# Wider product operands in the two-column units of an fp32 encoder kernel

## The chip, the core and the metric

The kernel runs on one core of a Trainium2 chip. The metric is the device time of one execution in microseconds. TensorE multiplies 128x128 tiles, VectorE, ScalarE and GpSimd work element by element, and the queue of SyncE issues nearly all loads. In rows of the profile they are PE (PEld for its weight loads), DVE, ACT, POOL and SP.

## What is computed

Two residual layers, each with a mixer and a dense feed-forward block, on 256 tokens of width 2048, in fp32. The mixer of layer 0 (a convolution beside windowed attention) is not touched. The change concerns two places:

```python
def short_conv_mixer(h, w_in, conv_w, w_out):
    bg, cg, u = jnp.split(h @ w_in, 3, axis=-1)
    y = bg * causal_depthwise_conv(cg * u, conv_w)
    return y @ w_out

def swiglu_ffn(h, w_gate, w_up, w_down):
    return (jax.nn.silu(h @ w_gate) * (h @ w_up)) @ w_down
```

The inner width of the feed-forward block is 5632.

## The kernel before

An fp32 product is made of three matmuls: each operand is split into a high part and the remainder (the low part), and high x high, high x low and low x high are added in PSUM. A weight tile of 128 k rows and 512 columns is loaded raw, ScalarE copies it rounded into `w_hi` (L1253), VectorE subtracts that copy from the raw tile into `w_lo` (L1744; for every second slot of the plain jobs GpSimd does, L640), and TensorE streams both past the activations.

Where two products share their activations (gate and up in the feed-forward block, c and u in the short convolution), a *unit* makes 512 columns of both for 256 tokens, that is two token tiles. There are 26 units: 11 in each feed-forward block, in chunks of 3, 4 and 4, and 4 in the short convolution. Between the chunks stand plain jobs of the down projection, and behind each unit of the short convolution one plain job and the taps of a convolution on VectorE (L2354).

Of a unit's 16 k tiles, 6 are handled by a scheme that makes a 2x2 block product from 7 products instead of 8: the k tiles 0-2 are paired with 4-6, and the operands of the products are differences of raw blocks and of token tiles (`xS`). The other 10 k tiles are *rests*: plain operands of two k tiles for both token tiles. The 17 operands of a unit are called steps here and numbered from its start, o in the code. Steps 0, 1, 3, 5, 6, 9 and 12 are products (`PRODUCT_PLACES`), the others rests. The four raw blocks lie in `s_raw`, and VectorE overwrites places with differences (`remake`, L2170).

Each product goes into a PSUM bank of its own or is added into one; VectorE makes the sums of banks that the scheme asks for in `snap` (L2174), ScalarE copies one bank out first (L1608).

All engines run in an order written out by hand, with semaphores. `w_hi` and `w_lo` have 12 tiles. In units and behind them each operand takes three tiles (`SK`), so four operands are in the ring, and ScalarE's copy for an operand waits until the matmuls of the operand that held the tiles are through:

```python
if o in HELD_BEFORE:
    act.wait_ge(w_used, HELD_BEFORE[o] + 1)
nc.scalar.activation(w_hi[:, tiles_of(o), :], raw(o), ACT.Copy).then_inc(w_hi_ready, 1)
```

TensorE waits for the low part of a step ahead of its first matmul (`low_done`). Loads of plain operands go through a ring of four (`w_raw`); a load waits until the low part of the operand four back is made. Units that follow a norm (three of them) also wait for the last block of x, which is transposed and split inside the unit.

Of the kernel before, what the change touches and what calls it, by code (L numbers as in the profile page):

```python
# [30 lines left out]
F32 = mybir.dt.float32  # L31
# [27 lines left out]
class Plan:  # L59
# [3 lines left out]
    def __init__(self):  # L63
# [16 lines left out]
        self.place = SLOT_K  # L80

    def wider_places(self):
        self.place, self.next_tile = SK, 0

    def operand(self, loaded, on_pool):

        n = SLOT_K if self.place == SLOT_K else SK
        first = self.next_tile
        held = [h for h in self.holder[first:first + n] if h is not None]
# [14 lines left out]
    def unit(self, name):  # L104


        self.units[name] = (len(self.units), self.slots, list(self.pair_uses))
        for i in range(UNIT_OPS):
            self.operand(i not in PRODUCT_PLACES, False)
        self.pair_uses = [uses + 1 for uses in self.pair_uses]  # L110
# [26 lines left out]
def encoder_kernel(nc, x_in, w_in, w_out, sc_in, sc_out, w_gate, w_up, w_down, cols_in, tables_in, out):  # L137
# [22 lines left out]
    assert CHUNKS[-1][1] == NF and KD == 16 and SK == 3  # L160
# [66 lines left out]
    def plan_sums(norm):  # L227


        for t in range(TT):  # L230
            plan.group(("x", norm, 0, t), high=True, low=True)
# [13 lines left out]
    DOWN_PAIRS = (2, 1, 2, 0)  # L245
# [5 lines left out]
    plan.wider_places()  # L251

    def plan_ffn(layer):
        for ch, (u0, u1) in enumerate(CHUNKS):
            for i in range(u0, u1):
                plan.unit((layer, i))
                for t in range(TT):
                    plan.group(("y", layer, i, t), high=True)
# [10 lines left out]
    for j in range(NJ):  # L269
        plan.unit(("sc", j))  # L270
        plan.job(("bg", j), 1, KD)
# [9 lines left out]
    UNIT_BASE = [o0 for _, o0, _ in plan.units.values()]  # L281
    UNIT_OF = {o0 + i: o0 for _, o0, _ in plan.units.values() for i in range(UNIT_OPS)}
# [3 lines left out]
    with ExitStack() as ctx:  # L286
# [62 lines left out]
        with ExitStack() as late:  # L349
            s_raw = sb("s_raw", [P, 4, SK, NB], F32, late)  # L350
            xS_hi = sb("xS_hi", [P, SK, SK, P], F32R, late)
            xS_lo = sb("xS_lo", [P, SK, SK, P], F32R, late)
            snap = sb("snap", [P, 4, NB], F32, late)
# [3 lines left out]
        with ExitStack() as late:  # L357
            late.enter_context(nc.sbuf_tensor("s_raw_too", [P, 4, SK, NB], F32))
            late.enter_context(nc.sbuf_tensor("xS_too", [P, 2, SK, SK, P], F32))
            late.enter_context(nc.sbuf_tensor("snap_too", [P, 4, NB], F32))  # L360
# [59 lines left out]
        t_made = sem("t_made")  # L420
        snapped = sem("snapped")
        w_sum_ready = sem("w_sum_ready")
        u2_ready = sem("u2_ready")
        u3_ready = sem("u3_ready")
        gated_ready = sem("gated_ready")
# [72 lines left out]
        def _(sp):  # L498
# [61 lines left out]
            def unit(name, gates, ups):  # L560

                n, o, _ = UNIT[name]

                def block(place, view, k0):
                    sp.dma_start(s_raw[:, place, :, :], view[:, k0:k0 + SK, :]).then_inc(s_loaded[place], 16)

                def rest(o, view, q):
                    ka, kb = REST_K[q]
                    place_free(o)
                    load_slot(o, view[:, ka:kb + 1:kb - ka, :])  # L570

                if n:
                    sp.wait_ge(t_made, 4 * n)
                    low_done(sp, UNIT_BASE[n - 1] + 6)
                block(0, gates, 0)
                block(1, ups, 4)
                rest(o + 2, ups, 0)
                if n:
                    low_done(sp, UNIT_BASE[n - 1] + 9)
                block(2, ups, 0)  # L580
                rest(o + 4, ups, 1)
                if n:
                    low_done(sp, UNIT_BASE[n - 1] + 12)
                block(3, gates, 4)
                rest(o + 7, gates, 0)
                rest(o + 8, ups, 2)
                rest(o + 10, gates, 1)
                rest(o + 11, ups, 3)
                rest(o + 13, ups, 4)
                rest(o + 14, gates, 2)  # L590
                rest(o + 15, gates, 3)
                rest(o + 16, gates, 4)
# [123 lines left out]
        def _(pe):  # L716
# [77 lines left out]
            def product(o, bank, hi, lo, start, stop=True):  # L794
# [1686 lines left out]
```

## Time and profile before

| what | value |
|---|---|
| median of 3 runs | 2071.34 us (2070.91 to 2071.87) |
| span of the profiled execution | 2069.8 us |
| TensorE busy | 2056.7 us, 99% |
| VectorE busy | 1460.5 us, 71% |
| ScalarE busy | 1112.0 us, 54% |
| GpSimd busy | 472.8 us, 23% |
| moved by DMA | 394.24 MB, mean 190 GB/s |

The span runs from the first to the last instruction of one profiled execution; the runs' times hold what lies around it as well. A row of the timeline is a start, a duration, the engine, the line, the operation and its tiles; in brackets stand the idle time of the engine just before it and what ended that. The duration of a matmul is its latency. Consecutive matmuls overlap, so the distance of their starts is what one costs.

### The profile page before, as it was taken

The numbers are of one execution on the slowest core, as the hardware profiler recorded it, in microseconds if no ns is written. First come the engines' busy times: TensorE is split into PE (matmuls) and PEld (weight loads), VectorE is DVE, ScalarE is ACT, GpSimd is POOL, SyncE is SP. The second block draws the span as 40 slices with busy tenths as digits, with TensorE's granted clock in tenths as the row PEclk, the third lists the DMA queues.
The fourth block names the chain that finished last, engine by engine and source line by source line (L and its number), as shares of the span: only waits on it lengthen the run. The fifth ranks groups of instructions, "written<-read, shape, count | busy, mean of one in ns | idle before, by whom it ended". The sixth has DMA issues, their size and how long they took to land.

```text
span 2069.8 us, 24344 instructions
## 1 busy us (share of the span) xinstructions
PE 2056.7 (99%) x9598; PEld 1716.2 (83%) x9598; DVE 1460.5 (71%) x1460; ACT 1112.0 (54%) x1265; POOL 472.8 (23%) x260
## 2 busy tenths in 40 slices
PE   9999999999999999999999999999999999999999
PEld 8888788888888888888888888888888888888887
DVE  5788879836886368864776784488638983488832
ACT  6687656544555345544654554455445554455542
POOL 3777530041001410014111104400130003300033
PEclk9999999999999999999999999999999999999999
DMA  7534365556655566545566555565565555655555
GB/s 255 179 116 139 127 212 183 193 191 200 234 200 161 186 213 236 190 155 186 188 214 224 158 188 184 190 225 205 160 237 176 189 184 193 234 183 183 193 189 167
DMA packets 208466, 394.24 MB, mean 190 GB/s; under 512 B 11360, under 2 KB 21984, under 8 KB 208352
## 3 DMA queue, kind: packets, MB, share of 16 engines
q1 hardware_dynamic: 207776, 392.21, 57.2%
q8 instruction: 76, 1.25, 0.2%
q10 hardware_dynamic: 576, 0.47, 0.1%
q14 instruction: 38, 0.31, 0.0%
HBM read 390.54 MB, written 2.10 MB: 190 GB/s over the span
## 4 chain that ended last, share of the span: by engine, by line
PE 97%; DVE 2%; ACT 0%; issue 0%; POOL 0%; DVEq 0%; ACTq 0%; POOLq 0%
PE pair L734 13%; PE pair L736 13%; PE pair L735 13%; PE pair L815 11%; PE pair L817 11%; PE pair L816 11%; PE pair L800 6%; PE pair L802 6%; PE pair L801 6%; PE tbank L830 2%; PE pair L754 1%; PE pair L756 1%; PE pair L755 1%; PE pair L944 1%; DVE w_lo L1744 0%; PE pair L860 0%
## 5 line engine op out<-in xcount | busy, mean ns | idle before, releaser
L1253 ACT ACTIVATE w_hi<-w_raw 128x1024 fp32r<-128x1024 f32 x584 | 615.4, 1059 | 594.2 <-PE pair L736 288.3
L1744 DVE TENSOR_TENSOR w_lo<-w_raw,w_hi 128x1024 fp32r<-128x1024 f32 x425 | 541.5, 1276 | 371.8 <-ACT w_hi L1253 371.1
L640 POOL TENSOR_TENSOR w_lo<-w_raw,w_hi 128x1024 fp32r<-128x1024 f32 x159 | 389.7, 2452 | 1569.6 <-ACT w_hi L1253 1569.6
L815 PE MATMUL pair<-w_hi,xT_hi 128*128 128x512 f32 x1040 | 404.7, 389 | 0.4 <-DVE w_lo L1744 0.4
L817 PE MATMUL pair<-w_hi,xT_lo 128*128 128x512 f32 x1040 | 404.7, 389 | 0.0
L816 PE MATMUL pair<-w_lo,xT_hi 128*128 128x512 f32 x1040 | 404.6, 389 | 0.0
L1253 ACT ACTIVATE w_hi<-s_raw 128x1536 fp32r<-128x1536 f32 x182 | 270.9, 1488 | 183.3 <-PE pair L817 124.7
L1744 DVE TENSOR_TENSOR w_lo<-s_raw,w_hi 128x1536 fp32r<-128x1536 f32 x182 | 318.3, 1760 | 63.2 <-ACT w_hi L1253 63.0
L734 PE MATMUL pair<-w_hi,yT_hi 128*128 128x512 f32 x696 | 271.7, 390 | 0.0
L736 PE MATMUL pair<-w_hi,yT_lo 128*128 128x512 f32 x696 | 271.0, 389 | 0.0
L735 PE MATMUL pair<-w_lo,yT_hi 128*128 128x512 f32 x696 | 270.7, 389 | 0.0
L815 PEld LDWEIGHTS pair<-w_hi,xT_hi 128*128 128x128 f32 x1040 | 195.2, 188 | 41.3 <-DVE w_lo L1744 0.8
L817 PEld LDWEIGHTS pair<-w_hi,xT_lo 128*128 128x128 f32 x1040 | 195.2, 188 | 40.6
L816 PEld LDWEIGHTS pair<-w_lo,xT_hi 128*128 128x128 f32 x1040 | 195.2, 188 | 40.5
L2170 DVE TENSOR_TENSOR s_raw<-s_raw 128x1536 f32<-128x1536 f32 x104 | 182.1, 1751 | 0.0
L736 PEld LDWEIGHTS pair<-w_hi,yT_lo 128*128 128x128 f32 x696 | 130.6, 188 | 27.3
L735 PEld LDWEIGHTS pair<-w_lo,yT_hi 128*128 128x128 f32 x696 | 130.7, 188 | 26.9
L734 PEld LDWEIGHTS pair<-w_hi,yT_hi 128*128 128x128 f32 x696 | 130.7, 188 | 26.8
L2174 DVE TENSOR_TENSOR snap<-pair,snap 128x512 f32<-128x512 f32 x156 | 134.6, 863 | 24.9 <-PE pair L817 24.9
L800 PE MATMUL pair<-w_hi,xT_hi 128*128 128x512 f32 x312 | 123.6, 396 | 0.0
L802 PE MATMUL pair<-w_hi,xT_lo 128*128 128x512 f32 x312 | 121.8, 390 | 0.0
L801 PE MATMUL pair<-w_lo,xT_hi 128*128 128x512 f32 x312 | 121.3, 389 | 0.0
(203 smaller groups left out, 2565.4 us busy)
## 6 DMA issues: line engine op xcount, KB each, us to landing
w_raw<-in_w_down SPq DMA_DIRECT2D x176, 512.0 KB, 4.3
w_raw<-in_w_up SPq DMA_DIRECT2D x110, 512.0 KB, 5.8
w_raw<-in_w_gate SPq DMA_DIRECT2D x110, 512.0 KB, 4.0
w_raw<-in_sc_in SPq DMA_DIRECT2D x72, 512.0 KB, 4.2
s_raw<-in_w_gate SPq DMA_DIRECT2D x44, 768.0 KB, 8.0
s_raw<-in_w_up SPq DMA_DIRECT2D x44, 768.0 KB, 7.8
w_raw<-in_w_in SPq DMA_DIRECT2D x52, 512.0 KB, 4.3
w_raw<-in_w_out SPq DMA_DIRECT2D x32, 512.0 KB, 4.1
```

The lines of the kernel that those rows point to most:

```text
L640: nc.gpsimd.tensor_tensor(w_lo[at], raw(o), w_hi[at].bitcast(F32), ALU.subtract).then_inc(w_lo_pool, 1)
L734: nc.tensor.matmul(o, hi(k, t), w_hi[:, r + kk, :], start=first, stop=False)
L735: nc.tensor.matmul(o, hi(k, t), w_lo[:, r + kk, :], start=False, stop=False)
L736: mm = nc.tensor.matmul(o, lo(k, t), w_hi[:, r + kk, :], start=False, stop=end)
L800: nc.tensor.matmul(bank, hi[:, k, :], w_hi[:, r + k, :], start=(start and k == 0), stop=False)
L801: nc.tensor.matmul(bank, hi[:, k, :], w_lo[:, r + k, :], start=False, stop=False)
L802: mm = nc.tensor.matmul(bank, lo[:, k, :], w_hi[:, r + k, :], start=False, stop=(stop and k == SK - 1))
L815: nc.tensor.matmul(b, x_hi(k, t), w_hi[:, r + kk, :], start=(first[t] and kk == 0), stop=False)
L816: nc.tensor.matmul(b, x_hi(k, t), w_lo[:, r + kk, :], start=False, stop=False)
L817: mm = nc.tensor.matmul(b, x_lo(k, t), w_hi[:, r + kk, :], start=False, stop=end)
L1253: nc.scalar.activation(w_hi[:, tiles_of(o), :], raw(o), ACT.Copy).then_inc(w_hi_ready, 1)
L1744: nc.vector.tensor_tensor(w_lo[at], raw(o), w_hi[at].bitcast(F32), ALU.subtract).then_inc(w_lo_dve, 1)
```

## The change

The k tiles 0-3 are now paired with 4-7, so a product has four k tiles (`SK = 4`) and eight k tiles are left as four pairs of rests for each of the two products. A unit has 15 steps: 0, 1, 2, 5, 8, 9 and 12 are products, the others rests. Raw blocks and products take four tiles of the ring, rests and plain operands two.

```diff
-SK = 3
-UNIT_OPS = 17
-PRODUCT_PLACES = {0: 0, 1: 1, 3: 0, 5: 3, 6: 0, 9: 2, 12: 3}
-MADE = {3: 1, 6: 2, 9: 3, 12: 4}
-REST_K = ((3, 7), (8, 9), (10, 11), (12, 13), (14, 15))
+SK = 4
+UNIT_OPS = 15
+PRODUCT_PLACES = {0: 0, 1: 0, 2: 3, 5: 0, 8: 2, 9: 1, 12: 3}
+MADE = {1: 1, 5: 3, 8: 2, 12: 4}
+REST_K = ((8, 9), (10, 11), (12, 13), (14, 15))
...
-        n = SLOT_K if self.place == SLOT_K else SK
+        n = SLOT_K if loaded else SK
```

Sums of banks are made in PSUM. A product that is needed in a second sum is copied by ScalarE into that sum's bank ahead of the next product (`seed_gate`, `seed_up`), and two partial sums are copied into `mixed` (`snapshot`); silu reads PSUM. One sum of two banks is left on VectorE (`up_sums`). Gates alternate between two pairs of banks from unit to unit.

```diff
-                bank_sum(snap[:, 0:2, :], banks[0][:, :, :], snap[:, 0:2, :]).then_inc(pair_read[0], 1)
...
-            def snapshot(n, o):
+            def seed_gate(o, g):
                 act.wait_ge(w_used, o + 1)
...
+                nc.scalar.activation(pairs[g][0][:, :], pairs[g][1][:, :], ACT.Copy).then_inc(seeded, 1)
+            def seed_up(o):
+                act.wait_ge(w_used, o + 2)
+                nc.scalar.activation(pairs[1][1][:, :], pairs[1][0][:, :], ACT.Copy).then_inc(seeded, 1)
+            def snapshot(t, used, g):
+                act.wait_ge(w_used, used)
+                nc.scalar.activation(mixed[:, t, :], pairs[g][1][:, :], ACT.Copy).then_inc(snapped, 1)
```

TensorE's order in a unit; the second wait is for a seed, the third and fourth for snapshots:

```diff
+                product(o, gate1, xT_hi[:, 0:SK, tok(0)], xT_lo[:, 0:SK, tok(0)], True)
...
+                product(o + 1, up0, xT_hi[:, 0:SK, tok(1)], xT_lo[:, 0:SK, tok(1)], True)
+                pe.wait_ge(seeded, 2 * n + 1)
+                product(o + 2, gate0, xT_hi[:, SK:2 * SK, tok(0)], xT_lo[:, SK:2 * SK, tok(0)])
...
+                pe.wait_ge(seeded, 2 * n + 2)
+                rest(o + 3, 0, 1)
+                rest(o + 4, 1, 1)
...
+                product(o + 5, gate1, xS_hi[:, 0, :, :], xS_lo[:, 0, :, :])
+                rest(o + 6, 2, 1)
+                rest(o + 7, 3, 1)
+                pe.wait_ge(snapped, 2 * n + 1)
+                product(o + 8, gate1, xS_hi[:, 1, :, :], xS_lo[:, 1, :, :])
+                product(o + 9, up0, xS_hi[:, 2, :, :], xS_lo[:, 2, :, :])
+                pe.wait_ge(snapped, 2 * n + 2)
+                rest(o + 10, 0, g)
+                rest(o + 11, 1, g)
+                product(o + 12, gate1, xT_hi[:, SK:2 * SK, tok(1)], xT_lo[:, SK:2 * SK, tok(1)])
+                rest(o + 13, 2, g)
+                rest(o + 14, 3, g)
```

The raw blocks are loaded one behind another, each once its place was last read in the unit before (steps 5, 8, 9 and 12):

```diff
+                block(0, gates, 0, 5)
+                block(2, ups, 0, 8)
+                block(1, ups, SK, 9)
+                block(3, gates, SK, 12)
+                rest(o + 3, ups, 0)
...
```

VectorE's order is written anew. In a unit that follows a unit, its start stood like this before, from the sum of the last unit's up banks to the multiplication with the last unit's gates (two raw low parts, one difference, then a rest):

```order
L2174 TENSOR_TENSOR snap<-pair,snap 128x1024
L1744 TENSOR_TENSOR w_lo<-s_raw,w_hi 128x1536 x2
L2170 TENSOR_TENSOR s_raw<-s_raw 128x1536
L1744 TENSOR_TENSOR w_lo<-w_raw,w_hi 128x1024
L2174 TENSOR_TENSOR snap<-pair,snap 128x1024
L1744 TENSOR_TENSOR w_lo<-s_raw,w_hi 128x1536
L2194 TENSOR_TENSOR mixed<-snap,gated 128x1024
```

Now the same stretch, with the last rest of the unit before behind the sum:

```order
L2184 TENSOR_TENSOR mixed<-pair,mixed 128x1024
L1751 TENSOR_TENSOR w_lo<-w_raw,w_hi 128x1024
L1751 TENSOR_TENSOR w_lo<-s_raw,w_hi 128x2048
L2176 TENSOR_TENSOR s_raw<-s_raw 128x2048 x2
L1751 TENSOR_TENSOR w_lo<-s_raw,w_hi 128x2048
L2176 TENSOR_TENSOR s_raw<-s_raw 128x2048
L1751 TENSOR_TENSOR w_lo<-s_raw,w_hi 128x2048
L2192 TENSOR_TENSOR mixed<-mixed,gated 128x1024
```

The low parts of steps 0, 1 and 2 now have three differences between them; before, one difference stood ahead of the low part of step 2.

On the same engine, behind the taps of the short convolution, where the second unit of that layer begins, before:

```order
L2357 TENSOR_SCALAR scaled<-cT,cols 128x2x128 x4
L2354 SCALAR_TENSOR_TENSOR scaled<-cT,cols,scaled 128x2x128 x8
L1744 TENSOR_TENSOR w_lo<-s_raw,w_hi 128x1536 x2
L2170 TENSOR_TENSOR s_raw<-s_raw 128x1536
L1744 TENSOR_TENSOR w_lo<-w_raw,w_hi 128x1024
```

And now:

```order
L2332 TENSOR_SCALAR scaled<-cT,cols 128x2x128 x4
L2329 SCALAR_TENSOR_TENSOR scaled<-cT,cols,scaled 128x2x128 x8
L1751 TENSOR_TENSOR w_lo<-s_raw,w_hi 128x2048
L2176 TENSOR_TENSOR s_raw<-s_raw 128x2048 x2
L1751 TENSOR_TENSOR w_lo<-s_raw,w_hi 128x2048
L2176 TENSOR_TENSOR s_raw<-s_raw 128x2048
```

The taps keep their place; the row behind them is the one of the first pair.

## Rows read from the trace of the kernel before

**Rows 1.** The page: span, TensorE's busy time, and the chain that ended last.

```profile
span 2069.8 us, 24344 instructions
...
PE 2056.7 (99%) x9598; PEld 1716.2 (83%) x9598; DVE 1460.5 (71%) x1460; ACT 1112.0 (54%) x1265; POOL 472.8 (23%) x260
...
PE 97%; DVE 2%; ACT 0%; issue 0%; POOL 0%; DVEq 0%; ACTq 0%; POOLq 0%
```

**Rows 2.** Timeline of TensorE in a steady unit: start, duration, engine, line, tiles.

```profile
812.38 0.39 PE L800 MATMUL pair<-w_hi,xS_hi 128*128 128x512 f32 x1
...
814.42 0.39 PE L815 MATMUL pair<-w_hi,xT_hi 128*128 128x512 f32 x1
...
819.86 0.39 PE L800 MATMUL pair<-w_hi,xT_hi 128*128 128x512 f32 x1
```

**Rows 3.** Timeline of ScalarE there: high parts of two and three tiles.

```profile
820.12 1.06 ACT L1253 ACTIVATE w_hi<-w_raw 128x1024 fp32r<-128x1024 f32 x1 [1.66 <-PE pair L817]
...
827.60 1.49 ACT L1253 ACTIVATE w_hi<-s_raw 128x1536 fp32r<-128x1536 f32 x1 [0.95 <-PE pair L817]
```

**Rows 4.** Timeline of VectorE there: low parts and a difference.

```profile
829.12 1.76 DVE L1744 TENSOR_TENSOR w_lo<-s_raw,w_hi 128x1536 fp32r<-128x1536 f32 x1 [0.69 <-ACT w_hi L1253]
...
837.54 1.75 DVE L2170 TENSOR_TENSOR s_raw<-s_raw 128x1536 f32<-128x1536 f32 x1
839.21 1.22 DVE L1744 TENSOR_TENSOR w_lo<-w_raw,w_hi 128x1024 fp32r<-128x1024 f32 x1
840.35 3.42 DVE L1744 TENSOR_TENSOR w_lo<-s_raw,w_hi 128x1536 fp32r<-128x1536 f32 x2
```

**Rows 5.** Groups by line and shape: count, busy us, mean ns, idle before.

```profile
L1608 ACT ACTIVATE snap<-pair 128x512 f32<-128x512 f32 x26 | 15.5, 598 | 4.4 <-PE pair L802 2.9
```

**Rows 6.** Timeline of TensorE at the start of layer 0's first unit.

```profile
297.67 0.39 PE L800 MATMUL pair<-w_hi,xT_hi 128*128 128x512 f32 x1
...
300.04 0.47 PE L800 MATMUL pair<-w_hi,xS_hi 128*128 128x512 f32 x1 [0.17 <-DVE w_lo L1744]
...
302.75 0.50 PE L815 MATMUL pair<-w_hi,xT_hi 128*128 128x512 f32 x1 [0.43 <-DVE w_lo L1744]
...
305.61 1.04 PE L830 MATMUL tbank<-ident,xs 128*128 128x128 f32 x8
```

**Rows 7.** Timeline of VectorE ahead of that unit and in it.

```profile
290.59 2.75 DVE L1744 TENSOR_TENSOR w_lo<-s_raw,w_hi 128x1536 fp32r<-128x1536 f32 x1
...
294.64 1.29 DVE L1763 TENSOR_TENSOR xT_lo<-scaled,xT_hi 128x512 fp32r<-128x512 f32 x2
...
301.48 1.22 DVE L1744 TENSOR_TENSOR w_lo<-w_raw,w_hi 128x1024 fp32r<-128x1024 f32 x1
```

**Rows 8.** Timelines where the second and the third short-convolution unit begin.

```profile
1069.85 3.41 DVE L1744 TENSOR_TENSOR w_lo<-s_raw,w_hi 128x1536 fp32r<-128x1536 f32 x2
...
1073.43 0.39 PE L800 MATMUL pair<-w_hi,xT_hi 128*128 128x512 f32 x1
...
1133.98 3.42 DVE L1744 TENSOR_TENSOR w_lo<-s_raw,w_hi 128x1536 fp32r<-128x1536 f32 x2
...
1138.73 1.27 ACT L1620 ACTIVATE gated<-pair,rstd 128x512 f32<-128x512 f32 x2 [1.60 <-PE pair L736]
```

**Rows 9.** Timelines where the first short-convolution unit begins, behind a norm.

```profile
1001.50 1.47 ACT L1253 ACTIVATE w_hi<-s_raw 128x1536 fp32r<-128x1536 f32 x1
...
1008.34 0.39 PE L800 MATMUL pair<-w_hi,xT_hi 128*128 128x512 f32 x1
```

**Rows 10.** TensorE's two longest waits, and windows behind them (PEclk, DMA share, GB/s last).

```profile
201.84 0.47 PE L734 MATMUL pair<-w_hi,oT_hi 128*128 128x512 f32 x1 [1.99 <-DVE oT_lo L1821]
...
241.46 3.69 PE L1010 MATMUL tbank<-q_tok,ones 128*128 128x256 f32 x16 [1.63 <-ACT q_tok L1450]
...
202.00:204.00 2.00, 2.00 (x7) 1.61 (x7) 1.83 (x2) 1.22 (x2) 1.86 (x3) 0.72 0.25 54
204.00:210.00 6.00, 6.00 (x23) 4.82 (x22) 2.52 (x5) 1.79 (x2) 5.45 (x4) 0.81 0.64 196
...
241.40:245.00 3.60, 3.54 (x17) 3.16 (x18) 3.40 (x5) 2.65 (x4) 0.00 (x0) 1.00 0.15 50
```

More of the change, by code:

```diff
@@ L102, in operand, with unit @@
         self.slots += 1
-    def unit(self, name):
-        self.units[name] = (len(self.units), self.slots, list(self.pair_uses))
+    def unit(self, name, gates):
+        self.units[name] = (len(self.units), self.slots, list(self.pair_uses), gates)
         for i in range(UNIT_OPS):
             self.operand(i not in PRODUCT_PLACES, False)
-        self.pair_uses = [uses + 1 for uses in self.pair_uses]
+        self.pair_uses[gates] += 1
+        self.pair_uses[1] += 1
     def job(self, name, pair, k_tiles, adds=False, slot_k=SLOT_K, on_vector=False):
@@ L230, in plan_sums @@
         for t in range(TT):
-            plan.group(("x", norm, 0, t), high=True, low=True)
+            plan.group(("x", norm, 0, t), high=(t == 0), low=True)
         plan.split(("s3", norm))
@@ L255, in plan_ffn @@
             for i in range(u0, u1):
-                plan.unit((layer, i))
+                plan.unit((layer, i), 2 if i % 2 == 0 else 0)
                 for t in range(TT):
@@ L269, in encoder_kernel @@
     for j in range(NJ):
[L270 to L271 removed]
+        plan.unit(("sc", j), 0)
+        plan.job(("bg", j), 2, KD)
         for t in range(TT):
@@ L280, in encoder_kernel @@
     JOB, GROUP, HIGH, LOW, SLOTS = plan.jobs, plan.groups, plan.highs, plan.lows, plan.slots
-    UNIT_BASE = [o0 for _, o0, _ in plan.units.values()]
-    UNIT_OF = {o0 + i: o0 for _, o0, _ in plan.units.values() for i in range(UNIT_OPS)}
+    UNIT_BASE = [o0 for _, o0, _, _ in plan.units.values()]
+    UNIT_OF = {o0 + i: o0 for o0 in UNIT_BASE for i in range(UNIT_OPS)}
     TILE_AT, HELD_BEFORE = plan.tile_at, plan.before
@@ L792, in z_lo, with product @@
                 return zT_lo[:, k, tok(t)]
-            def product(o, bank, hi, lo, start, stop=True):
+            def product(o, bank, hi, lo, start=False):
                 r = TILE_AT[o]
@@ L813, in rest @@
                         b = pairs[pair][t][:, :]
-                        end = last[t] and kk == SLOT_K - 1
-                        nc.tensor.matmul(b, x_hi(k, t), w_hi[:, r + kk, :], start=(first[t] and kk == 0), stop=False)
-                        nc.tensor.matmul(b, x_hi(k, t), w_lo[:, r + kk, :], start=False, stop=False)
-                        mm = nc.tensor.matmul(b, x_lo(k, t), w_hi[:, r + kk, :], start=False, stop=end)
+                        nc.tensor.matmul(b, x_hi(k, t), w_hi[:, r + kk, :], start=False, stop=False,
+                                         skip_group_check=True)
+                        nc.tensor.matmul(b, x_hi(k, t), w_lo[:, r + kk, :], start=False, stop=False,
+                                         skip_group_check=True)
+                        mm = nc.tensor.matmul(b, x_lo(k, t), w_hi[:, r + kk, :], start=False, stop=(kk == SLOT_K - 1),
+                                              skip_group_check=True)
                 mm.then_inc(w_used, 1)
@@ L1104, in unit @@
                     x_transposes(norm, NJ - 1)
-                product(o + 3, e, xT_hi[:, 0:SK, tok(1)], xT_lo[:, 0:SK, tok(1)], True)
-                if norm is not None:
                     x_split(norm, 2)
-                rest(o + 4, 1, 1, (False, False))
+                pe.wait_ge(seeded, 2 * n + 2)
+                rest(o + 3, 0, 1)
+                rest(o + 4, 1, 1)
                 if before is not None:
```

250 lines of the change are left out of this document (94 added, 156 removed).

## The prediction

> **What bounds the kernel now.** I read the page first. TensorE is busy for 2056.7 of a span of 2069.8 us and the chain that ended last is 97% TensorE [rows 1]: the kernel is a queue of matmuls, and every other engine matters only where it delivers late. So the first price is that of one matmul. The list's mean of 0.39 us is its latency, not its cost: the timeline of TensorE in a unit shows nine matmuls of a product between 812.38 and 814.42 and 24 of two further steps up to 819.86 [rows 2], which is 0.2267 us from start to start. A step of 12 matmuls therefore takes 2.72 us.
>
> Next I read how an operand gets ready. When a step's matmuls are through, its tiles are free, ScalarE makes the high part, VectorE the low part, and TensorE may start. ScalarE's copy starts 0.26 us after the next step's first matmul (820.12 against 819.86) [rows 2, 3]; it takes 1.06 us for 1024 elements and 1.49 for 1536 [rows 3]; VectorE starts 0.03 us behind it (827.60 + 1.49, then 829.12) [rows 3, 4]. VectorE's own pace is read from starts, too: 837.54 to 839.21 is 1.67 us for 1536 elements, 839.21 to 840.35 is 1.14 us for 1024 [rows 4]. Each further tile of 512 costs VectorE 0.53 us and ScalarE 0.43.
>
> **What the change takes away.** A unit had 7 products of 3 tiles with 3 matmuls each and 10 rests of 12 matmuls: 63 + 120 = 183. It gets 7 products of 4 tiles and 8 rests: 84 + 96 = 180. There are 26 units (one snapshot each) [rows 5]; 78 matmuls x 0.2267 = 17.7 us, all on the path. This is the whole gain.
>
> **What it makes larger.** A made or raw operand grows from 1536 to 2048 elements. From the slopes, ScalarE's copy becomes 1.49 + 0.43 = 1.92 us, a VectorE operation 1.67 + 0.53 = 2.20 us from start to start, and the last of a row ends 1.76 + 0.54 = 2.30 us after its start.
>
> **What it moves.** In the old unit VectorE reached step 2 after two low parts and one difference. Now steps 0, 1 and 2 are all products, step 1's operand is made in the unit, and VectorE runs in one row: low 0, difference, difference, low 1, difference, low 2 (the first order fence). Low 0 can't be early: step 0's tiles were held by the step four back, step 11 of the unit before. I follow that chain from the start of step 12: release 0.26, copy 1.92, hand-over 0.04, five starts of 2.20 = 11.00, last operation 2.30, hand-over to TensorE 0.10 (301.48 + 1.22, then 302.75) [rows 6, 7]; together 15.62 us. TensorE has steps 12, 13, 14, 0 and 1 meanwhile, 13.60 us. It waits 2.02 us, about 0.35 ahead of step 1 and 1.67 ahead of step 2. A restart costs a little more: the step from 302.75 to 305.61 took 2.86, not 2.72 [rows 6], so 0.14. That is 2.16 us in each unit that follows a unit: two in the first chunk, three in each of the others, 16 in the two layers. 16 x 2.16 = +34.6 us.
>
> The four units that open the second and third chunks follow loaded operands of two tiles. There the ring holds six operands, step 0's tiles are free after the step five back, 2.72 us earlier, and the chain has 16.32 us for its 15.62: no wait.
>
> The three short-convolution units behind another one find VectorE in the convolution's taps. Its first low part starts at 1069.85, 3.58 ahead of the unit's start at 1073.43 [rows 8]; the fourth unit repeats this within 0.05. In the third it starts at 1133.98, some 4.5 ahead of the unit (1138.73 less 0.26) [rows 8]. From that start, low 2 is through after 11.00 + 2.30 + 0.10 = 13.40, and it is due 5.44 after the unit's start: late by 4.4, 3.5 and 4.4, with three restarts +12.7 us.
>
> Three units open on a new norm. In the first short-convolution unit ScalarE takes up the first block at 1001.50 [rows 9]; with 1.92 + 0.04 low 0 starts 4.88 ahead of 1008.34, and step 2 is late by 3.1, and about 0.4 later again, because the last block of x is now needed by step 6 instead of step 11. The first unit of layer 1 repeats these rows. In the first unit of layer 0 VectorE was slowed (2.75 us at 290.59) [rows 7]; that low part at 3.67 and the split behind it (2.67 us up to 295.93) end at 296.9, the five operations left take 4 x 2.20 + 2.30 + 0.10 = 11.2, and step 2 starts at 308.1 instead of 297.67 + 5.44 = 303.1: 5.0 late. The old waits of this unit, 1.0 us by the starts at 300.04 and 302.75 against nine matmuls each [rows 6], go. Together 3.5 + 3.5 + 4.0 + restarts 0.4 = +11.4 us. The square root of a norm then sits between VectorE's low 13 and low 14, ahead of the next unit's first copy: 0 to 1.2 us in two places, I take 0.6, +1.2.
>
> **What is hidden.** The sums on VectorE become two seeds and two snapshots on ScalarE per unit, against one snapshot. Copies from PSUM to PSUM are not in the trace; the nearest row is PSUM to SBUF, 0.60 us [rows 5]; I take that and bound it by 0 and 1.2. ScalarE comes to the seed for step 2 after the copies of steps 1 and 2 and two silus, near 3.7 us into the unit, so it is there by 4.3 (4.9 at the upper bound), and TensorE asks at 7.5: nothing on the path. Without that cover each seed would cost its 0.6. The blocks come as four loads of 1 MB behind one another on SP's queue. The last is issued once low 12 of the previous unit is through, and what is queued behind it are the next unit's rests, whose places were free before and which are needed 15 us later: nothing. VectorE's other work has room: 11 x 2.20 + 8 x 1.14 and some 3.5 us of sums and products are 37 us of a unit's 44, so it waits for step 0's copy and not the copy for it.
>
> The sum: -17.7 + 34.6 + 12.7 + 11.4 + 1.2 = +42.2, span 2112.0. The runs' median stands 1.5 us above the span (2071.34 against 2069.8), which I keep: **2113.5 us**.
>
> One place to weigh against the Trainium skill. The starts put VectorE's operations 2.20 us apart, with the last ending after 2.30 [rows 4]. "VectorE: DVE Perf Modes", section "The TRN2 errata", gives an fp32 tensor_tensor of 2048 elements 2291 ns. Taken as the distance between starts as well, that would add 5 x 0.09 us in each of 22 units, some 10 us, and the sum would be 2123. This case's starts lie closer than its durations, so I stay with them.
>
> **Rivals.** *The clock falls in the new waits.* After a wait of 1.99 us (at 201.84) the granted clock reads 0.72 for 2 us and 0.81 for 6, which is 0.56 + 1.14 = 1.7 us lost to the lower level, 1.2 instead of 2.4 GHz; after a wait of 1.63 us (at 241.46) it stays 1.00 [rows 10]. The waits here show as about 1.5 in the list (a matmul's latency hides 0.16), nearer to the second row. Only the short-convolution units and layer 0's first show 2 us or more, and there the wait ahead of step 2 swallows a slow step 1. If it fell in every unit as at 201.84, 22 x 1.7 = 37 us come on top: 2150 us.
>
> *The row of steady units fits after all.* If a release or hand-over in them were quicker than I read, or the ring let low 0 start earlier, the 16 steady units would lose 0 to 1 us: -17.7 + 25.3 + 0 to 16 gives 2079 to 2095. Against it: each term of the chain has a row, and they add up to 2 us too much, not to a tenth.
>
> *The other side: VectorE is quicker on wide operands.* The place is the row of six. At 1.80 us each instead of 2.20 the steady units lose nothing, the others 2 us less each, and the time is 2071.3 - 17.7 + 25.3 - 12 = 2067; from there down the change wins, to 2054 with no wait at all. The slope from 1024 to 1536 elements speaks against it: nothing in it falls off.
>
> *The change doesn't do what it says*: the same arithmetic with 78 fewer matmuls stands in the instruction lists, so only the time is open.
>
> **How the numbers follow.** The forecast, 2100 to 2126 (its 44 waits' hand-overs at +-0.2 us each, wide operations up to 0.09 longer), 0.64; the falling clock, 2126 to 2150, 0.14; the fit of the steady units, 2079 to 2095, 0.13; quick VectorE or no wait, 2054 to 2067, 0.09. The range leaves out the lower rival and the upper half of the clock's: 2079 to 2140. What a measurement here can tell from no change is about 0.2%, 4 us; faster by more has 0.08 (nearly all of the last case), within 0.02, slower 0.90.
>
> **What would show it.** Of the changed kernel: TensorE waits for VectorE's w_lo from s_raw, twice at the start of a unit, 1.5 to 2 us together in a steady one and 4 in a short-convolution one, some 50 us in all; the chain that ended last passes through VectorE for over a tenth of the span; low 0 starts 2.2 us after step 12's first matmul, and the six operations stand gapless; the units behind a chunk's end don't wait. I am wrong if VectorE's wide operations stand under 2 us apart, if TensorE waits for ScalarE's seeds or for a load, or if the granted clock falls in steady units.

## The result and the profile after

The changed kernel takes 2116.58 us (median of 4 runs) against 2071.61 for the kernel before, run beside it. The ratio is 1.0224, with a 95% interval of 1.0208 to 1.0239: 2% slower, where 2113.5 was predicted. The profiled execution has a span of 2114.0 us against 2069.8, so 44.2 us have to be found.

The page of the changed kernel, to be read beside [rows 1] (span, busy times, the chain that ended last):

```profile
span 2114.0 us, 23870 instructions
...
PE 2053.7 (97%) x9520; PEld 1700.0 (80%) x9520; DVE 1535.2 (73%) x1275; ACT 1153.3 (55%) x1288; POOL 489.3 (23%) x260
...
PE 80%; DVE 14%; issue 4%; ACT 3%; ACTq 0%; DVEq 0%; POOL 0%; POOLq 0%
```

TensorE has its 78 matmuls less, but the chain that was 97% TensorE now runs through VectorE for 14% of the span. TensorE's waits, by line and by what ended them (total us, times, longest), name the operand, and two places that are no units:

```profile
PE pair L791 <- DVE w_lo L1751: 44.5, 42, 2.7
PE pair L725 <- DVE w_lo L1751: 2.4, 1, 2.4
...
PE pair L725 <- POOL w_lo L631: 0.8, 1, 0.8
```

A steady unit on TensorE: its step 0, step 1 and step 2 (compare the matmuls 0.2267 us apart in [rows 2]):

```profile
628.09 0.39 PE L791 MATMUL pair<-w_hi,xT_hi 128*128 128x512 f32 x1
...
631.18 0.47 PE L791 MATMUL pair<-w_hi,xT_hi 128*128 128x512 f32 x1 [0.21 <-DVE w_lo L1751]
...
635.58 0.47 PE L791 MATMUL pair<-w_hi,xT_hi 128*128 128x512 f32 x1 [1.43 <-DVE w_lo L1751]
```

The row of six on VectorE ahead of that step 2, answering to [rows 4]:

```profile
622.14 2.29 DVE L1751 TENSOR_TENSOR w_lo<-s_raw,w_hi 128x2048 fp32r<-128x2048 f32 x1 [2.04 <-ACT w_hi L1251]
624.35 4.49 DVE L2176 TENSOR_TENSOR s_raw<-s_raw 128x2048 f32<-128x2048 f32 x2
628.75 2.28 DVE L1751 TENSOR_TENSOR w_lo<-s_raw,w_hi 128x2048 fp32r<-128x2048 f32 x1
630.95 2.29 DVE L2176 TENSOR_TENSOR s_raw<-s_raw 128x2048 f32<-128x2048 f32 x1
633.15 2.28 DVE L1751 TENSOR_TENSOR w_lo<-s_raw,w_hi 128x2048 fp32r<-128x2048 f32 x1
```

ScalarE there, answering to [rows 3]: the copy that starts the row, the next two copies, and the two seeds:

```profile
620.19 1.92 ACT L1251 ACTIVATE w_hi<-s_raw 128x2048 fp32r<-128x2048 f32 x1 [3.43 <-PE pair L811]
626.66 3.72 ACT L1251 ACTIVATE w_hi<-s_raw 128x2048 fp32r<-128x2048 f32 x2 [4.56 <-DVE s_raw L2176]
...
631.42 0.60 ACT L1601 ACTIVATE pair<-pair 128x512 f32<-128x512 f32 x1
...
634.19 0.58 ACT L1606 ACTIVATE pair<-pair 128x512 f32<-128x512 f32 x1 [0.24 <-PE pair L795]
```

VectorE idles 2.04 us until the copy is there (620.19 + 1.92, then 622.14), and then works without a gap: six operations 2.20 us apart. The last ends at 635.43, and TensorE, ready since 634.1, starts at 635.58. The seeds end at 632.0 and 634.8; TensorE asks for them at 635.58 and one step later.

Cutting the timelines of TensorE at the first matmul of each chunk, unit and job gives the stretches below, in us. The last four columns are experiments told of next.

| stretch | before | after | early release | third later | second later | last kernel |
|---|---|---|---|---|---|---|
| ahead of the first unit | 297.67 | 298.28 | 297.31 | 297.94 | 299.24 | 297.78 |
| layer 0, chunk of three units | 128.35 | 135.03 | 132.99 | 132.63 | 136.93 | 129.83 |
| layer 0, first chunk of four | 168.70 | 172.48 | 165.98 | 168.04 | 172.12 | 165.98 |
| first short-convolution unit | 42.41 | 45.20 | 45.16 | 47.75 | 47.25 | 41.75 |
| second | 42.41 | 46.24 | 46.23 | 44.54 | 46.10 | 41.86 |
| third | 42.40 | 45.27 | 45.27 | 43.62 | 45.16 | 41.89 |
| fourth | 42.41 | 46.28 | 46.29 | 46.22 | 46.15 | 41.88 |
| from there to the next unit | 113.43 | 116.19 | 116.17 | 116.22 | 116.17 | 113.44 |
| layer 1, chunk of three units | 127.22 | 132.94 | 130.87 | 132.02 | 134.72 | 125.53 |

The other three chunks of four repeat the third row within 0.1, and the jobs between are the same in all. Against before, the changed kernel loses 0.6 ahead of the units, 6.7 and 5.7 in the chunks of three, 3.8 in each of four chunks of four (15.0), 13.4 in the short-convolution units and 2.8 behind them: 44.2.

### The profile page after: what moved, and what is told of

Same layout as the page of the kernel before. It is cut to its first block, busy times and chain, and to the rows that moved or that the text cites. A ratio compares the mean times of both kernels' runs of the same rounds, so it can differ in the third digit from the quotient of the medians.

```text
span 2114.0 us, 23870 instructions
## 1 busy us (share of the span) xinstructions
PE 2053.7 (97%) x9520; PEld 1700.0 (80%) x9520; DVE 1535.2 (73%) x1275; ACT 1153.3 (55%) x1288; POOL 489.3 (23%) x260
## 4 chain that ended last, share of the span: by engine, by line
PE 80%; DVE 14%; issue 4%; ACT 3%; ACTq 0%; DVEq 0%; POOL 0%; POOLq 0%
PE pair L725 11%; PE pair L727 11%; PE pair L726 11%; PE pair L807 7%; PE pair L811 7%; PE pair L809 7%; DVE s_raw L2176 6%; DVE w_lo L1751 6%; PE pair L791 6%; PE pair L795 5%; PE pair L793 5%; PE tbank L825 2%; ACT w_hi L1251 2%; DVE scaled L2329 1%; PE pair L745 1%
## 5 line engine op out<-in xcount | busy, mean ns | idle before, releaser
L1251 ACT ACTIVATE w_hi<-w_raw 128x1024 fp32r<-128x1024 f32 x532 | 547.1, 1057 | 377.5 <-DMA w_raw<-in_w_down 108.0
L1751 DVE TENSOR_TENSOR w_lo<-s_raw,w_hi 128x2048 fp32r<-128x2048 f32 x182 | 417.6, 2294 | 148.4 <-ACT w_hi L1251 148.4
L1251 ACT ACTIVATE w_hi<-s_raw 128x2048 fp32r<-128x2048 f32 x182 | 345.7, 1911 | 225.5 <-DVE s_raw L2176 124.4
L807 PE MATMUL pair<-w_hi,xT_hi 128*128 128x512 f32 x832 | 324.2, 390 | 0.0
L811 PE MATMUL pair<-w_hi,xT_lo 128*128 128x512 f32 x832 | 323.9, 389 | 0.0
L809 PE MATMUL pair<-w_lo,xT_hi 128*128 128x512 f32 x832 | 323.7, 389 | 0.0
L2176 DVE TENSOR_TENSOR s_raw<-s_raw 128x2048 f32<-128x2048 f32 x104 | 235.5, 2285 | 0.0
L791 PE MATMUL pair<-w_hi,xT_hi 128*128 128x512 f32 x416 | 166.8, 401 | 44.5 <-DVE w_lo L1751 44.5
L807 PEld LDWEIGHTS pair<-w_hi,xT_hi 128*128 128x128 f32 x832 | 156.2, 188 | 33.1 <-issue 0.9
L811 PEld LDWEIGHTS pair<-w_hi,xT_lo 128*128 128x128 f32 x832 | 156.1, 188 | 32.6
L809 PEld LDWEIGHTS pair<-w_lo,xT_hi 128*128 128x128 f32 x832 | 156.2, 188 | 32.3
L795 PE MATMUL pair<-w_hi,xT_lo 128*128 128x512 f32 x416 | 163.5, 393 | 0.0
L793 PE MATMUL pair<-w_lo,xT_hi 128*128 128x512 f32 x416 | 163.5, 393 | 0.0
L791 PEld LDWEIGHTS pair<-w_hi,xT_hi 128*128 128x128 f32 x416 | 78.7, 189 | 76.8 <-ACT pair L1606 32.6
```

The lines of the kernel that those rows point to most:

```text
L791: nc.tensor.matmul(bank, hi[:, k, :], w_hi[:, r + k, :], start=(start and k == 0), stop=False, skip_group_check=True)
L793: nc.tensor.matmul(bank, hi[:, k, :], w_lo[:, r + k, :], start=False, stop=False, skip_group_check=True)
L807: nc.tensor.matmul(b, x_hi(k, t), w_hi[:, r + kk, :], start=False, stop=False, skip_group_check=True)
L809: nc.tensor.matmul(b, x_hi(k, t), w_lo[:, r + kk, :], start=False, stop=False, skip_group_check=True)
L811: mm = nc.tensor.matmul(b, x_lo(k, t), w_hi[:, r + kk, :], start=False, stop=(kk == SLOT_K - 1), skip_group_check=True)
L1751: nc.vector.tensor_tensor(w_lo[at], raw(o), w_hi[at].bitcast(F32), ALU.subtract).then_inc(w_lo_dve, 1)
```

## The experiments

The theory is that of the prediction: the row of six on VectorE starts when step 0's tiles are released and is 2 us too long, and every us taken off its start or its length comes off each unit that waits. Each run has one edit on the changed kernel unless said otherwise. The first five were executed once each. The kernel before alone spreads from 2070.2 to 2080.7 us over all its executions, so differences of a few us in their times say little; they are read from the stretches and timelines.

**Earlier release.** Step 12's product, whose four tiles step 0 of the next unit takes over, moves two steps forward. The two rests that stood there follow it, in the order of every engine, and step 0's tiles come free one step earlier.

```diff
-PRODUCT_PLACES = {0: 0, 1: 0, 2: 3, 5: 0, 8: 2, 9: 1, 12: 3}
+PRODUCT_PLACES = {0: 0, 1: 0, 2: 3, 5: 0, 8: 2, 9: 1, 10: 3}
...
-                rest(o + 10, 0, g)
-                rest(o + 11, 1, g)
-                product(o + 12, gate1, xT_hi[:, SK:2 * SK, tok(1)], xT_lo[:, SK:2 * SK, tok(1)])
+                product(o + 10, gate1, xT_hi[:, SK:2 * SK, tok(1)], xT_lo[:, SK:2 * SK, tok(1)])
+                rest(o + 11, 0, g)
+                rest(o + 12, 1, g)
```

> Only the order of three steps in a unit changes: the product of step 12 becomes step 10, and two rests move behind it. Matmuls, VectorE's row of six and all loads stay. Step 0's tiles are then held by a product that ends four steps ahead of the unit instead of three. Theory (ring release plus VectorE's row): the chain of 15.6 us has 16.3 us, so both waits vanish in the 16 units that follow a unit, 16 x 2.17 = 35 us less, span 2079; the short-convolution units and the units behind a norm, which start from other places, keep their waits. Rival (VectorE's row is simply too much work for it at the start of a unit, or the seeds hold TensorE): the row and the seeds are the same, so the time stays at 2114.

Measured: 2084.75 us, span 2083.0, so 31.0 us shorter than the changed kernel. In the chunks of four no wait is left, and each takes 165.98 us: 2.72 less than before, which is 4 units x 0.68 us (three matmuls x 0.2267). This is the gain of the change with nothing lost, seen by itself. TensorE's waits in this run:

```profile
PE pair L791 <- DVE w_lo L1751: 20.5, 13, 2.7
```

The thirteen are those of the units behind a norm, behind its square root, and behind the taps. There the row starts late for other reasons, and the release changes little. That is why 31 us came and not the 35 expected: the two units behind a square root follow a unit as well, and they kept their waits. About 1.0 of the 31.0 us is no effect of the edit; it lies ahead of the units (297.31 against 298.28), where the granted clock differs (last section).

**The third difference later.** The difference between the low parts of steps 1 and 2 moves behind that of step 3, so the row is one operation shorter.

```diff
-                dve.wait_ge(t_made, 4 * n + 1)
-                remake(0, 1, 0)
                 lows(o + 2, o + 3)
...
-                lows(o + 3, o + 5)
+                lows(o + 3, o + 4)
+                dve.wait_ge(t_made, 4 * n + 1)
+                remake(0, 1, 0)
+                lows(o + 4, o + 5)
```

> Only the third difference of a unit moves, from ahead of low 2 to behind low 3; its result is first read by step 5. Theory: the row ahead of step 2 is 2.2 us shorter, the wait ahead of step 2 goes in all 22 units with waits, the one ahead of step 1 (0.35 us in steady units, 2.7 in short-convolution units) stays: 22 x 1.68 = 37 us less, span 2077. Rival (seeds hold step 2): 2114.

Measured: 2093.64 us, span 2091.9. A steady unit takes 42.21 us instead of 43.90 (583.50 to 625.71 between two starts of step 1): the wait ahead of step 2 is gone, that of 0.21 ahead of step 1 stays, as the theory says. The run gave 22 of the 37 us expected. Some 11 of the missing ones lie in the units that open on a norm. There the difference pushes back ScalarE's copy for step 5, and the split of x's last block behind it; step 6 waits, in the first short-convolution unit for 2.61 us:

```profile
1033.13 0.47 PE L807 MATMUL pair<-w_hi,xT_hi 128*128 128x512 f32 x1 [2.61 <-DVE w_lo L1751]
```

Another 2.6 us lie in the four units that open the second and third chunks, which had no wait: their step 6 now waits 0.30 to 0.32 us, and each takes 0.65 longer. The last 1.6 lie in the fourth short-convolution unit. There the granted clock fell behind the wait ahead of step 1 (0.68 from 1221.1 to 1224.1), and with no wait ahead of step 2 behind it the slow matmuls count.

**The second difference later**, ahead of the fourth. It is one operation less in the row as well, and a count of operations would give it the same 1.7 us.

```diff
                 dve.wait_ge(s_loaded[1], 16 * (n + 1))
-                remake(2, 1, 2)
-                lows(o + 1, o + 2)
                 dve.wait_ge(t_made, 4 * n + 1)
...
-                dve.wait_ge(t_made, 4 * n + 3)
+                remake(2, 1, 2)
+                dve.wait_ge(t_made, 4 * n + 2)
```

> Only the second difference of a unit moves, from ahead of low 1 to ahead of the fourth difference; its result is first read by step 8. VectorE's row ahead of step 2 has five operations instead of six. Rival (every operation taken out of the row gives back its 2.2 us): span about 2075. Theory: low 1 also waits for ScalarE's copy of step 1 (1.92 us), which starts only when the first difference is through; the second difference fills exactly that hole, so taking it out moves low 1 by 0.12 us: 22 x 0.12 = 3 us less, span 2111.

Measured: 2121.63 us, span 2119.8. A steady unit takes 43.78 us, 0.12 less, and VectorE's timeline shows why:

```profile
626.99 2.28 DVE L2176 TENSOR_TENSOR s_raw<-s_raw 128x2048 f32<-128x2048 f32 x1
631.25 2.29 DVE L1751 TENSOR_TENSOR w_lo<-s_raw,w_hi 128x2048 fp32r<-128x2048 f32 x1 [1.99 <-ACT w_hi L1251]
```

Step 1's operand is the first difference, which ScalarE has to copy before VectorE can make its low part. That takes 1.92 us, and the second difference stood in just this gap. It cost the row almost nothing where it was; in the norm units its new place gave step 6 waits of 2.0 to 2.2 us.

**Seeds twice.** Each copy from PSUM to PSUM is made two times over, so 1.2 us instead of 0.6.

```diff
+                link(nc.scalar.activation(pairs[g][0][:, :], pairs[g][1][:, :], ACT.Copy))
                 nc.scalar.activation(pairs[g][0][:, :], pairs[g][1][:, :], ACT.Copy).then_inc(seeded, 1)
```

> ScalarE makes each of the two seed copies of a unit twice, one behind the other with a wait between, 0.6 to 0.7 us more for each. Theory: the first seed ends about 3.6 us ahead of step 2 and the second 4 us ahead of step 3, so nothing moves: span 2114. Rival (the list of waits names the seed's line behind TensorE's weight loads, 32.6 us in all, so the seeds are part of the wait): each of 26 units loses 0.6 to 1.3 us, 2130 to 2148.

Measured: 2116.95 us, span 2115.2, 0.4 and 1.2 above the changed kernel; the chunks of four and the four short-convolution units stay within 0.3 us of theirs, so the seeds are hidden. What the span gained lies in the stretch behind the last of these units (117.78 against 116.19), which holds no seed. It is the granted clock. Behind the wait in the plain job there (2.44 us in the changed kernel, 2.45 here) it stays at 1.00 in the first and falls to 0.53 here. The changed kernel (granted clock third from the end):

```profile
1297.00:1300.00 3.00, 3.00 (x14) 2.45 (x14) 0.84 (x1) 0.17 (x1) 0.00 (x0) 1.00 0.63 167
```

This run:

```profile
1297.00:1300.00 3.00, 3.00 (x9) 2.35 (x8) 0.39 (x1) 0.00 (x0) 0.00 (x0) 0.53 0.83 216
```

**GpSimd at rest beside the last taps.** This is for the wait of 2.4 us outside the units. It stands in the plain job behind the fourth short-convolution unit, where the low part comes behind the taps. VectorE's taps there in the changed kernel, and GpSimd's low parts beside them:

```profile
1286.97 1.14 DVE L2332 TENSOR_SCALAR scaled<-cT,cols 128x256 f32<-128x256 f32 x4 [7.73 <-ACT cT L1710]
1288.03 7.54 DVE L2329 SCALAR_TENSOR_TENSOR scaled<-cT,cols,scaled 128x256 f32<-128x256 f32 x8
...
1288.84 5.27 POOL L631 TENSOR_TENSOR w_lo<-w_raw,w_hi 128x1024 fp32r<-128x1024 f32 x2 [7.30 <-ACT w_hi L1251]
```

```diff
-        plan.job(("bg", j), 2, KD)
+        plan.job(("bg", j), 2, KD, on_vector=(j == NJ - 1))
...
-        plan.job(("sc_out", nb), OUT_PAIRS[nb], KD)
+        plan.job(("sc_out", nb), OUT_PAIRS[nb], KD, on_vector=(nb == 0))
```

> The changed kernel with the low parts of the last plain job behind a short-convolution unit, and of the first job behind it, all on VectorE, so that GpSimd rests while VectorE works on the last taps. This is about a wait of 2.44 us in the last of these plain jobs (at 1296.77), which the prediction had not foreseen. Theory: GpSimd's two low parts (5.27 us from 1288.84) slow the taps that VectorE works on beside them: 7.54 us for eight, where the kernel before had 3.25 (at 1259.86) with GpSimd idle. Without them the taps take about 3.3 us again, the wait of 2.44 is gone, the stretch from the end of the last unit to the next norm is 113.4 to 113.8 us long instead of 116.19, and the span is near 2111.4. Rival, the low part is late because it stands behind the taps in VectorE's order: the taps stay near 7.5 us or the wait near 2.4, and the span is 2114, or more for the low parts that VectorE has taken over (1.14 us each).

Measured: 2112.84 us, span 2111.1. VectorE's taps in this run:

```profile
1287.76 3.25 DVE L2329 SCALAR_TENSOR_TENSOR scaled<-cT,cols,scaled 128x256 f32<-128x256 f32 x8
1290.93 4.62 DVE L1751 TENSOR_TENSOR w_lo<-w_raw,w_hi 128x1024 fp32r<-128x1024 f32 x4
```

The stretch is 113.43 us, as before the change. The taps were slowed, and the low part behind them was late for that. What put GpSimd beside them is argued from the code, not tested: plain operands now take two tiles of twelve, not three, so ScalarE may run six operands ahead instead of four. In the changed kernel it makes four copies in one go from 1286.75 and hands GpSimd its work while VectorE is in the taps.

**Earlier rows.** On top of the earlier release, half of the taps go behind the row into the next unit, ScalarE's two squares behind the row's first copy, and the norm's square root into ScalarE's gap between its first two copies.

```diff
-                short_conv(j)
+                short_conv(j, 0, 6)
...
+                    short_conv(gate_before, 6, 10)
                 lows(o + 5, o + 6)
...
-                highs(at, o + 3)
+                highs(at, o + 1)
+                if norm is not None:
+                    x_squares(NJ - 2)
+                if root_of is not None:
+                    norm_root(root_of)
+                highs(max(at, o + 1), o + 3)
```

> The changed kernel with the earlier release of the run before (span 2083.0) and three more edits that let VectorE begin the row of six earlier: half of the taps of a convolution (6 operations of 12) move behind the row into the next unit; in the units that open on a norm, ScalarE's two squares of x's third block (1.5 us) move behind the first copy of the row; the square root of a norm moves from the end of a unit into the gap that ScalarE has between its first two copies of the next unit. Theory: what is left above the kernel before is late starts of the row and nothing else. The units behind taps lose their waits (12.4 us with their slow clock), the norm units 1.5 each, the units behind a norm's root 1 each, the last plain job 2.7: 2083.0 - 12.4 - 3.0 - 2.0 - 2.7 = 2062.9, about 2064.5 in the measured time, 0.3% under the kernel before. Rival, the moved taps and squares are only late elsewhere in the unit (VectorE has some 37 us of work in 41): new waits at steps 3 to 8 give back half or more, and the time is 2070 to 2075.

Measured: 2071.43 us, ratio to the kernel before 0.9998 (0.9988 to 1.0008), span 2068.6. No wait moved to later steps, so the rival fell too, but only 14.4 of the 20.1 us came. The waits ahead of step 1 are gone, or 0.25 at most, in all but layer 0's first unit; those of 0.9 to 1.4 ahead of step 2 stay. The row starts earlier, though not early enough for its last operation. The plain job behind the fourth short-convolution unit has lost its wait too (113.43 us), though GpSimd still works beside the taps there: this run makes their second half behind that job's low parts, so slow taps hold up none of them.

**The same with GpSimd at rest beside all taps**, an edit on the run before.

```diff
-        plan.job(("bg", j), 2, KD)
+        plan.job(("bg", j), 2, KD, on_vector=True)
...
-        plan.job(("sc_out", nb), OUT_PAIRS[nb], KD)
+        plan.job(("sc_out", nb), OUT_PAIRS[nb], KD, on_vector=(nb == 0))
```

> The run before this one with the low parts of the four plain jobs behind short-convolution units, and of the job behind them, all on VectorE, so that GpSimd doesn't slow the taps. Theory: where GpSimd's part runs beside the taps eight of them take 5.40 us instead of 3.25; the rows of the second and fourth short-convolution unit start about 1 us earlier than in the run before (2.15 us of taps, half of them moved, against one low part more of 1.14 us). If those units wait no more in the run before, nothing is won: the same time within 1 us, 2064. If they still wait, up to 2 us less. Rival, GpSimd's help is needed in the plain jobs, whose steps take TensorE 2.72 us against 1.14 on VectorE: new waits there and 2068 or more.

Measured: 2069.84 us, ratio 0.9997 (0.9987 to 1.0006), span 2067.7. The second and fourth short-convolution unit gain 1.06 and 1.00 us, as expected; 1.2 us go in the stretch ahead of the first unit, with nothing changed in it: behind a wait of 1.99 us in layer 0's mixer (at 201.93 in both runs) the granted clock from 204 to 206 reads 1.00 in the run before and 0.50 here. In time the two kernels can't be told apart.

**Two differences later**, on top of that, in the units that still wait: the second behind the low part of step 1, the third behind that of step 3.

```diff
-                remake(2, 1, 2)
+                if not late:
+                    remake(2, 1, 2)
...
                 lows(o + 1, o + 2)
-                dve.wait_ge(t_made, 4 * n + 1)
-                remake(0, 1, 0)
+                if late:
+                    remake(2, 1, 2)
...
+                if late:
+                    dve.wait_ge(t_made, 4 * n + 1)
+                    remake(0, 1, 0)
+                lows(o + 4, o + 5)
```

> The run before (earlier release, taps and squares moved, no GpSimd beside the taps; span 2067.7) with a shorter row in the units that still wait in it: those that open on a norm, the one behind each of these, and the three behind taps. In them the second difference goes behind the low part of step 1, the third behind the low part of step 3, and the second half of the split of x's last block behind the low part of step 5, so that the low part of step 2 comes two places earlier at step 1's end of the row and one earlier at step 2's. Theory: the waits left in that run (2.68, six of 1.4 and three of 0.9, each with 0.14 for the restart) are the row's length and nothing else; one operation less (2.20 us) takes away all those at step 2 and leaves about 0.5 at step 1 and 1.4 at step 2 of layer 0's first unit: 2067.7 - 5 x 1.55 - 3 x 1.05 - 1.0 to 2.7 (its slow clock) = 2054 to 2056, about 2056.5 measured, 0.7% under the kernel before. Rival, each operation taken out of the row is late at the step that it was moved to (step 5, 6 or 8), as when the third difference alone was moved in the norm units: 2064 to 2070.

Measured: 2074.28 us, ratio 1.0010 (0.9998 to 1.0021), span 2071.8. The expectation forgot what the third run had shown. With the second difference out of its gap VectorE stands idle there and makes the difference afterwards, where it does cost its 2.2 us:

```profile
1003.25 2.28 DVE L2187 TENSOR_TENSOR s_raw<-s_raw 128x2048 f32<-128x2048 f32 x1
1007.64 2.29 DVE L1759 TENSOR_TENSOR w_lo<-s_raw,w_hi 128x2048 fp32r<-128x2048 f32 x1 [2.10 <-ACT w_hi L1251]
1009.85 2.29 DVE L2187 TENSOR_TENSOR s_raw<-s_raw 128x2048 f32<-128x2048 f32 x1
```

That is 0.4 us more in each unit behind taps. The units that open on a norm lose 1.6 us each, because the rival came true in them as well: step 6 now waits 1.45 to 1.54 us.

**The last kernel: only the third difference later.** The second one is back in the gap; the split of x's last block is cut into its two halves, as in the run before, with the second half and step 6's low part ahead of the fourth difference.

```diff
                 lows(o + 5, o + 6)
+                if norm is not None:
+                    x_split(norm, NJ - 1, scale=False)
+                    lows(o + 6, o + 7)
...
-                if norm is not None:
-                    x_split(norm, NJ - 1)
-                lows(o + 6, o + 8)
+                lows(o + 6 if norm is None else o + 7, o + 8)
```

> The run before showed that the second difference costs the row nothing where it stood: VectorE waited 2.05 us for ScalarE's copy in its place. Here it is back there, and the third difference alone stays behind the low part of step 3, in the same units; in those that open on a norm, the low part of step 6 goes ahead of the fourth difference (step 6 waited 1.5 us for it). All against the kernel of span 2067.7. Theory: one operation less between the first low part and that of step 2, with its place in the row left empty by nobody: the waits of 1.4 at step 2 (five, with 0.14 each) and of 0.9 in the units behind taps (three) go, and no step further on waits: 2067.7 - 5 x 1.5 - 3 x 1.0 = 2057.2, about 2059 measured, 0.6% under the kernel before. Layer 0's first unit keeps its 2.68 at step 1 and the slow clock behind it. Rival, the third difference is late at step 5, or what stands behind it at step 6 to 8: the norm units gain nothing, the rest at most 1 us each: 2063 or more.

Measured: 2058.47 us, ratio to the kernel before 0.9932 (0.9915 to 0.9949), span 2056.6. It beats both kernels. The chain that ended last is TensorE's again by its page:

```profile
PE 97%; DVE 2%; issue 0%; ACT 0%; POOL 0%; DVEq 0%; ACTq 0%; POOLq 0%
```

Of TensorE's waits in the units and the jobs between them one is left, and the one in the job ahead of them:

```profile
PE pair L791 <- DVE w_lo L1759: 2.7, 1, 2.7
...
PE pair L725 <- POOL w_lo L631: 0.8, 1, 0.8
```

The span is 13.2 us under that of the kernel before, of the 17.7 that the matmuls are worth; 3.5 of the missing 4.5 lie in layer 0's first chunk, which holds the wait of 2.7. About 1.0 of the 13.2 is the clock in layer 0's mixer, which reads 0.50 from 204 to 206 in the profile of the kernel before and 1.00 in this one. This is the changed kernel's arithmetic with nearly all its waits gone, so the 44.2 us had come from the waits and not from the arithmetic.

## Why the prediction came out as it did

| term | predicted | measured |
|---|---|---|
| 78 matmuls less | -17.7 | -17.7 (165.98 against 168.70 in four units of the first run) |
| 16 units that follow a unit | +34.6 | +34.6 (chunk of four: 3.78 + 2.72 = 6.50 for three units, 2.17 each) |
| three units behind taps | +12.7 | +12.6 |
| three units on a norm | +11.4 | +10.5 |
| square root of a norm, two units | +1.2 | +0.8 |
| plain jobs | 0 | +3.4 |
| sum | +42.2 | +44.2 |

**The row of six** was read rightly from slopes: 11.01 us from its first to its last start (11.00 predicted), 2.43 from there to TensorE's step (2.40). That the units which open the second and third chunks don't wait holds as well. The earlier release and the third difference each act on this row as its length says. The third experiment shows that the row is a chain through two engines and not a count of VectorE's operations; the prediction's sum was right on this only because VectorE, and not ScalarE, was the longer of the two in that gap.

**The units behind taps** lost 4.51, 3.55 and 4.55 us against 42.41 - 0.68, where 4.4, 3.5 and 4.4 with 0.13 each were predicted.

**The step that failed** is "What is hidden": it costed the plain jobs at nothing. It looked at seeds, loads and room on VectorE, and never asked whom the ring's two tiles per plain operand would let start sooner. ScalarE ran further ahead and GpSimd's low parts fell beside the taps (by the argument above), and the plain job behind the fourth short-convolution unit lost 2.8 us; the run with GpSimd at rest there gave back 2.76. The other 0.6 us stand ahead of the first unit, as a wait of 0.81 for GpSimd's low part in the last plain job there; all kernels with the new ring show it, and no run took it apart.

**The units on a norm** were mis-sized: 3.6, 3.5 and 3.4 instead of 4.1, 3.6 and 3.6. In layer 0's first unit step 2 starts 9.96 us after step 0 (298.28 to 308.24), where 10.43 were predicted. In the other two it is 3.11 late, as predicted, but the 0.4 that were to follow at step 6 don't: the changed kernel has no wait there. One appeared only where a run moved a difference in front of it. **The square root** cost 0.77 us in layer 0 and 0.07 in layer 1. Both lie inside the bounds given. The norm units and the root together came out 1.3 us lower than forecast while the plain jobs added 3.4, and the forecast, 3 us low, owes some of its closeness to that. The median stands 2.6 us above the profiled span, not 1.5: each execution stands 1.8 above its own span, and the profiled one is 0.8 under the median of the four.

**The clock** fell behind two of the new waits in the changed kernel, those of 2.57 and 2.63 us in the second and fourth short-convolution unit, and in no steady unit. Where it fell it cost nothing, for the reason given. In the changed kernel's second short-convolution unit step 1 runs at half clock, but step 2 waits for the low part anyway: 4.41 us from step 1 to step 2, just as in the third unit (1164.44 to 1168.85), where the clock stayed. Without the second wait it does cost, as the fourth unit of the run with the third difference later shows. TensorE there, and the window behind the wait (busy us by engine, then the granted clock, DMA share, GB/s):

```profile
1096.49 0.47 PE L791 MATMUL pair<-w_hi,xT_hi 128*128 128x512 f32 x1 [2.57 <-DVE w_lo L1751]
...
1100.90 0.46 PE L791 MATMUL pair<-w_hi,xT_hi 128*128 128x512 f32 x1
```

```profile
1097.30:1100.80 3.50, 3.50 (x10) 2.52 (x8) 3.50 (x3) 1.94 (x3) 0.00 (x0) 0.51 0.00 0
```

Of the rivals, the fit of the steady units and the quicker wide operations are excluded by the 2.20 us between starts. The 2123 us by "VectorE: DVE Perf Modes", section "The TRN2 errata", of the Trainium skill would need 2.29 between starts; durations are 2.28 to 2.29 here too, and starts 2.20 apart, so the measurement decides for the shorter.

## What to carry to other kernels

A change that cuts work on the bound engine is worth its matmuls only if the operands for them still come in time: follow the chain from the release of a tile to the matmul that needs it, engine by engine, and compare it with the work that the bound engine has meanwhile. When the chain is too long, look at what in it may stand elsewhere: an operation that fills another engine's time on the chain is free, one behind the last hand-over is not. And when a ring gets deeper, ask which engines will now run side by side that did not before.

## What the runs showed of the hardware

VectorE's taps are slower while GpSimd works beside them, by 0.8 to 0.9 of what GpSimd's part lasts: eight taps took 3.25 us with GpSimd at rest, 5.40 beside one low part of 2.49 us (at 1219.06 in the changed kernel), 7.54 beside two of 5.27. GpSimd's part is then hardly longer (2.64 each instead of 2.41). It can also be the other way round. In the kernel before, GpSimd began a low part while VectorE was in the last taps, where the expectation of the run with GpSimd at rest calls it idle; the taps kept their 3.25 us, and GpSimd's part took 4.55:

```profile
1259.86 3.25 DVE L2354 SCALAR_TENSOR_TENSOR scaled<-cT,cols,scaled 128x256 f32<-128x256 f32 x8
...
1261.95 4.55 POOL L640 TENSOR_TENSOR w_lo<-w_raw,w_hi 128x1024 fp32r<-128x1024 f32 x1 [3.98 <-ACT w_hi L1253]
```

Which of the two gives way, and why, no run here settles.

The length of a wait alone did not decide whether the granted clock fell. At the first unit of layer 0 TensorE waited 2.68 to 2.69 us in the changed kernel, in the run with the earlier release and in the last kernel, behind the same matmuls. The window behind it reads 1.00 (2.4 GHz) in the first of them and half of that, 1.2 GHz, in the second (0.50) and third (0.52). The changed kernel:

```profile
304.50:307.50 3.00, 2.32 (x11) 1.57 (x9) 3.00 (x2) 1.64 (x4) 0.00 (x0) 1.00 0.00 0
```

The earlier release:

```profile
303.00:306.00 3.00, 3.00 (x8) 2.32 (x9) 3.00 (x2) 1.53 (x2) 0.00 (x0) 0.50 0.00 0
```

The wait of 1.99 to 2.00 us in layer 0's mixer, near 202, behaves alike: from 204 to 206 the clock reads 0.50 in the kernel before, the changed kernel and two of the experiments, and 1.00 in the other seven. What tells them apart stays open. At this place it moves the span by 0.9 to 1.3 us, so differences of that size between single profiles are not the edit's.
